# First-layer index heads of a hybrid attention step: six logit buffers of their own, output chunks split later, a shorter first search step

**Profile.** The page is one execution under the profiler, slowest core; times in us unless marked ns, Lnnn a source line. Parts: engine busy times, 40 slices in busy tenths (PEclk is TensorE's granted clock), DMA queues, the critical chain, the costliest instruction groups (busy, mean ns, idle before and its releaser), DMA issues.

```text
span 760.5 us, 12210 instructions; the slowest of 8 cores (753.6 to 760.7 us)
## 1 busy us (share of the span) xinstructions
PE 700.3 (92%) x4458; PEld 592.6 (78%) x4458; DVE 511.3 (67%) x1021; ACT 413.8 (54%) x688; POOL 496.5 (65%) x507
## 2 busy tenths in 40 slices
PE   0989999999788989999999999999876899999998
PEld 0977646888466667888888888888655799999998
DVE  2776487998988942658666654546684389999642
ACT  4733355795596946544443434444297365565541
POOL 2568712617963830468888878878644188999894
PEclk9999999999899979999999999999996799999999
DMA  8945800009001300545546345564322156776681
GB/s 229 266 173 162 298 1 0 29 20 319 1 1 56 112 1 2 187 167 199 188 173 214 118 151 173 190 226 148 117 67 102 57 195 225 252 264 201 198 246 61
DMA packets 21627, 110.09 MB, mean 145 GB/s; under 512 B 2880, under 2 KB 5184, under 8 KB 12480
## 3 DMA queue, kind: packets, MB, share of 16 engines
q1 hardware_dynamic: 19552, 107.68, 42.8%
q10 hardware_dynamic: 2016, 1.64, 0.6%
HBM read 107.02 MB, written 2.29 MB: 144 GB/s over the span
## 4 chain that ended last, share of the span: by engine, by line
PE 67%; DVE 10%; ACT 8%; POOL 5%; issue 3%; DVEq 0%; POOLq 0%; ACTq 0%
PE s_banks L827 14%; PE bank L827 14%; PE s_banks L828 7%; PE bank L828 7%; PE s_banks L751 3%; PE bank L796 3%; DVE flags L1387 3%; PE bank L779 2%; POOL w_lo L407 2%; PE bank L653 2%; PE s_banks L674 2%; PE s_banks L826 2%; PE s_banks L676 2%; PE s_banks L675 2%; ACT w_hi L402 2%
## 5 line engine op out<-in xcount | busy, mean ns | idle before, releaser
L407 POOL TENSOR_TENSOR w_lo<-raw,w_hi 128x320 fp32r<-128x320 f32 (+5 forms) x327 | 349.3, 1096 | 138.9 <-ACT w_hi L402 137.8
L402 ACT ACTIVATE w_hi<-raw 128x2048 fp32r<-128x2048 f32 (+3 forms) x102 | 175.3, 1719 | 153.0 <-PE s_banks L826 64.7
L407 DVE TENSOR_TENSOR w_lo<-raw,w_hi 128x768 fp32r<-128x768 f32 (+5 forms) x93 | 115.1, 1238 | 39.3 <-ACT w_hi L402 39.2
L827 PE MATMUL s_banks<-xg_hl,w_hi 128*128 128x512 f32 (+1 forms) x420 | 131.7, 371 | 1.9 <-DVE x L1693 1.9
L828 PE MATMUL s_banks<-xg_hl,w_lo 128*128 128x256 f32 (+1 forms) x420 | 108.8, 259 | 0.0
L827 PE MATMUL bank<-h_hl,w_hi 128*128 128x512 f32 (+1 forms) x336 | 103.6, 372 | 0.0
L674 PE MATMUL s_banks<-w_hi,act_hi 128*128 128x512 f32 (+1 forms) x192 | 74.9, 390 | 17.5 <-POOL w_lo L407 17.3
L827 PEld LDWEIGHTS s_banks<-xg_hl,w_hi 128*128 128x128 f32 x420 | 79.0, 188 | 10.2 <-issue 2.0
L828 PE MATMUL bank<-h_hl,w_lo 128*128 128x256 f32 (+1 forms) x336 | 87.0, 259 | 0.0
L828 PEld LDWEIGHTS s_banks<-xg_hl,w_lo 128*128 128x128 f32 x420 | 79.7, 190 | 1.3
L675 PE MATMUL s_banks<-w_hi,act_lo 128*128 128x512 f32 (+1 forms) x192 | 71.5, 372 | 0.0
(11 more groups left out here) (210 smaller groups left out, 1479.6 us busy)
## 6 DMA issues: line engine op xcount, KB each, us to landing
raw<-in_w SPq DMA_DIRECT2D x66, 1024.0 KB, 5.9
raw<-in_w SPq DMA_DIRECT2D x32, 704.0 KB, 4.6
x_stage<-in_x_slots SPq DMA_DIRECT2D x8, 512.0 KB, 8.4
raw<-in_w SPq DMA_DIRECT2D x2, 656.0 KB, 11.8
consts<-in_consts SPq DMA_DIRECT2D x1, 1033.5 KB, 14.7
bias<-in_bias SPq DMA_DIRECT2D x1, 1028.0 KB, 7.5
score<-in_a_mask SPq DMA_DIRECT2D x1, 1024.0 KB, 4.8
kT_b<-in_cache_b_kT SPq DMA_DIRECT2D x1, 1024.0 KB, 10.7
```

The costliest lines, as they stand in the source:

```text
L402: act.activation(w_hi[i % RING][:, 0:w], raw[i % RING][:, 0:w], ACT.Copy).then_inc(hi_made, 1)
L407: return eng.tensor_tensor(w_lo[i % RING][:, c0:c1], raw[i % RING][:, c0:c1], w_hi[i % RING][:, c0:c1].bitcast(F32), ALU.subtract)
L827: pe.matmul(out[:, 0:2 * n], hi, x_hl[:, :, 0:n], start=first, stop=False)
```

**Old kernel.**

| | us |
|---|---|
| time before, median of 3 runs | 766.97 |
| lowest and highest of the 3 | 765.91, 768.48 |
| the profiled execution, its own time | 762.55 |
| its span on the slowest core (core 0) | 760.7 |
| spans of the other cores | 753.6 to 760.5 |

**Task.**

```python
rel = relu(einsum('btnd,bsd->btns', iq, ik))
score = where(admissible, einsum('btns,btn->bts', rel, iw), -inf)
sel_score, sel = top_k(score, topk)                  # A: keep topk keys of each query
logits = einsum('btkgd,btskd->btkgs', qg, k[sel]) * HEAD_DIM ** -0.5
out = einsum('btkgs,btskd->btkgd', softmax(logits), v[sel])
x = x + concat([out_a, out_b]) @ w_out               # then x + swiglu(rmsnorm(x))
```

**Modification.** Three edits, all in the attention of layer 0. The A heads get a region of their own, `L_index`, with six buffers of 1024 columns; it lies over `bias` and `band_mask`, which B has done with by then, and over part of `L`. A head m of A now waits for head m - 6, and the first six (m = 16 to 21) for those B heads whose buffers lie under theirs: 12 for the first four, 14 and 15 for the next two. The output chunks are split in steps 8, 9, 12 and 13 in place of 8, 9, 10 and 11. DVE's search items of the steps 0 to 5 become 1, 5, 6, 6, 5, 5 in place of 5 each (of which step 5 had only 3 left); their sum is the same, and from step 6 on nothing moves.

```diff
--- before.py
+++ after.py
@@ -132,7 +132,7 @@
 HALO_ITEMS = len(SEARCH)
 SEARCH += [("take_over", 0, None)] + bits_of(0, False, range(OWN_LATE - 1, -1, -1)) + finals_of(0)
 ITEMS_AFTER = {12: 4, 13: 4, 14: 6, 15: 3, **{u: 10 for u in range(16, 22)}, 22: 3, 23: 3, 24: 3}
-ITEMS_AT_STEP = [5] * 8 + [6] * 4
+ITEMS_AT_STEP = [1, 5, 6, 6, 5, 5, 5, 5] + [6] * 4
 
 OWN_SEARCH = [("count", True, b) for b in range(15, -1, -1)] + [("floor", None, None), ("distance", None, None)]
 OWN_SEARCH += [("count", False, b) for b in range(15, OWN_LATE - 1, -1)]
@@ -262,7 +262,7 @@
         kT_c, v_c = z("kT_c", [P, 3, P], 96), z("v_c", [P, 3, P], 97.5)
 
         bias, band_mask = z("bias", [P, 8, NB], 24), z("band_mask", [P, 2, 640], 33)
-        L = z("L", [P, 3 * 1024], 38)
+        L, L_index = z("L", [P, 3 * 1024], 38), z("L_index", [P, 6 * 1024], 24)
         added = [z(f"added{i}", [P, 640], kb) for i, kb in enumerate((102, 76, 58, 55, 104.5))]
         PT = z("PT", [P, 2048], 50)
         inv, y = z("inv", [P, 8, HD], 58), z("y", [P, 512], 60)
@@ -350,10 +350,10 @@
 
         def logits_of(job, n, h):
 
-            if job.kind == "C":
-                c = 1024 * (n % 3) + 256 * h
-            else:
-                c = 640 * ((2 * n + h) % 4) if job.kind == "B" else 1024 * ((2 * n + h) % 3)
+            if job.kind == "A":
+                c = 1024 * ((2 * n + h - 2 * PLANS[0].first[2]) % 6)
+                return L_index[:, c:c + job.width]
+            c = 1024 * (n % 3) + 256 * h if job.kind == "C" else 640 * ((2 * n + h) % 4)
             return L[:, c:c + job.width]
 
         def added_of(m):
@@ -364,7 +364,10 @@
 
             job, s = plan.jobs[plan.steps[n][0]], asem[0]
             m, b_heads = 2 * n + h, 2 * plan.first[2]
-            before = m - 4 if job.kind == "B" else max(m - 3, b_heads - 1)
+            if job.kind == "B":
+                before = m - 4
+            else:
+                before = max(m - 6, b_heads + (-4, -2, -1)[min(2, max(0, m - b_heads - 3))])
             if before >= 0:
                 eng.wait_ge(s.pt_mm, plan.probs_moved(before // 2, before % 2))
 
@@ -547,7 +550,7 @@
 
         def out_chunk_at(layer, n):
 
-            k = n - PLANS[0].first[2]
+            k = {8: 0, 9: 1, 12: 2, 13: 3}.get(n, -1)
             if layer:
                 k = -1 if n % 2 else n // 2
             return OUT[layer] + k if 0 <= k < RING else None
```

**Outcome.** The kernel now needs 1.0% less time.

The changed kernel took 759.0 us, the median of four runs (756.98 to 762.28), against 767.32 for the kernel before on the same chip; the ratio is 0.9899 with a 95% interval of 0.9864 to 0.9933. The forecast was 759.9. The profiled execution was the longest of the four, 762.28. In some executions of the runs further down one die ran at a lower clock and took longer; the ratios leave these out, the times in us do not.

A forecast was written before the change was run, and what follows sets the result against it. DVE, starting late, was taken to pace the A steps, then PE behind `logits(13)`, slowed by a clock fall on core 0. Core 2, 759.0 - 5.4 = 753.6, sets the end; 766.97 - 7.1 = 759.9 us, range 755.5 to 765.0.

The forecast's parts named there:

- The start of the A steps: With six buffers, DVE's first A logits wait for head 12, not 15, and start 2.96 us earlier, no less than 2.3.
- The finals: The own tile's scan, choose and mask on DVE, without POOL splitting beside them, fall from 6.33 to 4.47 us.
- PE's 5.4 us a core: PE starts `logits(13)` 4.8 us earlier and its second half no longer waits, 0.6 more: 5.4 us on every core.
- The end of DVE's waits for buffers in steps 13 to 15: These waits are on no path, as PE is full there, so their end brings nothing.
- The second split: ACT's 1.95 us chunk split in step 13 meets a wait like the first split's and costs nothing.
- The clock behind `logits(13)`: Core 0's 10.2 us at clock 0.50 behind the 2.16 us wait vanish, gaining 4.27 us; core 5 the same.
- The items: Search items moved behind step 1's logits start `logits(2)` 1.97 us earlier; 0.4 us remain at step 6, counted as nothing.
- The fall behind `logits(7)`: PE's 3.0 us wait before `logits(7)` may lower the clock, bringing the products of step 8 up to 2.2 us later.
- The sum: Core 2 becomes slowest at 753.6; span falls 7.1 us, the profiled execution becomes 755.4 and the median 759.9.
- the first rival: DVE stays last before step 12 as finals stay long; `logits(13)` gains 2.96 us, its clock fall remains: 764.0; chance 0.25.
- go into the clock: Rival: finals stay long and the wait before `logits(7)` sets off a 10.2 us fall: some 767, no change; chance 0.08.
- the low clock behind `logits(7)`: Rival of a slower kernel: clock stays low from B to A, 0.53 for 25 us, losing 11.8: 771.7; chance 0.04.

The follow-up runs named there:

- the third set: Four runs on one chip beside the kernel before (762.34 us): all three edits 754.72, old items 755.22, six items earlier 749.03, old buffers 759.61.
- the first (items alone): The new table of search items alone, on the kernel before (762.67 us on that chip): 760.12 us, ratio 0.9979.
- the second set: Four runs on one chip beside the kernel before (776.39 us): all three edits 766.12, old items 769.79, three items earlier 766.63, six items earlier 764.46.

**Why the prediction was right, and where it was not.**

In its main lines it was right: buffers and chunks give the gain, each by the wait or the contention that was named for it. That the median agrees to 0.9 us is in part luck, as terms missed both ways and the profiled execution did not end where it was said to end.

**The start of the A steps.** Right in kind. The first A logits stopped waiting for transposes. The lead was put at 2.96 us, no less than 2.3; buffers and chunks with the old items give 45.6 to 46.5 us behind `logits(0)` in the third set, against 48.1 to 48.6 before, so about 2.4. Most of what is missing is a wait for the products of step 8, 0.38 to 0.40 on six of these cores. The prediction had them "there or all but there", which fails where the clock is low for longer (0.89 to 2.04 on six cores of the changed kernel).

**The finals.** 4.31 us measured, 4.47 predicted, and the chunk move alone does it, so the 6.33 were not the operations' own. By the Trainium skill, page SBUF — State Buffer, section "SBUF: two separate sides", GpSimd's operations and those of VectorE that need the shared port pair lock each other out of it for a whole instruction. The trace agrees in step 5 of the changed kernel, where the choose at 225.14 took 2.01 us beside POOL's work, and 1.15 in the earlier trace rows; and POOL's eight pieces, 13.94 us beside the finals, take 4.96 and 4.97 for four each now.

**PE's 5.4 us a core.** The sum held, its parts less so. Core 3 compares like with like, since it ran 10.2 us at 1.2 GHz in both traces: its attention went from 105.33 to 99.86, 5.47 us. `logits(13)` starts 5.1 us earlier (4.8 predicted) and 0.4 is gained behind it (0.6 predicted). Five terms missed and all but cancelled. The first stands in PE's rows of core 3, `logits(10)` before, and two waits of the changed kernel:

```profile
244.87 2.64 PE L751 MATMUL s_banks<-kT_a,qT_a 64*128 64x512 f32 x8
```

```profile
243.59 0.90 PE L782 MATMUL bank<-consts,L_index 128*128 128x128 f32 x6 [0.65 <-ACT y L1105]
...
250.18 0.41 PE L782 MATMUL bank<-consts,L_index 128*128 128x128 f32 x2 [0.84 <-ACT PT L1099]
```

- PE was to have no wait from `logits(8)` to `logits(14)`. Three are left there: 0.65 and 0.84 for ACT, which are new, and 0.50 of DVE's ahead of `logits(12)`. In return the products of steps 9 to 11 took 2.78, 2.64 and 2.69 with a half-wait in them and take 1.78 each, 2.8 us that the sum did not have.
- The products of step 12 were to fall from 2.99 to 2.56, 0.43 of the sum. They keep 2.99.
- The second half of `logits(13)` was to stop waiting (0.56 us). It did not: 3.12 before, 3.13 after.
- The end of DVE's waits for buffers in steps 13 to 15 was to "bring nothing". It brings 1.1 us, since `logits(14)` and `logits(15)` at 2.56 held a wait in their second halves and take 1.99 without it. The prediction had read 2.56 as the full-speed duration.
- The second split, in step 13, was to meet a wait like that of the first and cost nothing. It makes the transposes behind it 0.7 us longer (1.53, a wait of 0.57 and 0.63 for the 2.06 of a whole row). The 3.0 us of room were those of the first split; at the place of the second, ahead of the copies of step 14, ACT of core 7 had less before than the 1.95 of a split:

```profile
277.44 2.06 ACT L1096 ACTIVATE PT<-bank 128x512 f32<-128x512 f32 x4 [1.50 <-PE bank L779]
```

**The clock behind `logits(13)`.** The fall is gone on cores 0 and 5, as predicted: their attention is 10.2 and 11.7 us shorter, 9.7 predicted. That core 2 would get nothing from falls of its own was wrong. It had run at a low clock for 6.8 us between 240 and 250, in its A steps, and there the clock is now 1.00; its attention is 7.3 us shorter, not 5.4, and its span 748.2 instead of the 753.6 that was to set the end.

**The items.** Counted at nothing. That holds in the third set, misses 1.6 us in the first (items alone) and 3.7 in the second. That the step-1 edit ends PE's wait ahead of `logits(2)` is right; the fall of the clock near it comes on cores 0 to 3 all the same (on core 0 at 200.0, ahead of these products). The fall behind `logits(7)`, kept in the range at up to 2.2 us, did come, on all eight cores of the changed kernel.

**The sum.** The median came out 0.9 us under the forecast, but not along its last step. The profiled execution was to become 755.4 and is 762.28: core 7's late start, 11.0 us later than before, took back more than its attention had gained (7.1), and cores 4 to 7 then ran at 0.94 to 0.96 from 320 to 520 us, where all had 1.00 before. That a fall of the clock somewhere else sets the end was one of the prediction's signs of being wrong, and the middle of cores 4 to 7 comes near it. Nor did the slowest and the fastest core come closer: 748.2 to 760.5, after 753.6 to 760.7; only their attention did. In the second set the change is worth 10.2 us and in the third 7.4, where 7.1 were predicted.

**The rivals.** With the finals left long, the first rival gave a gain of 3 us, as the fall behind `logits(13)` was to remain. The run with the buffers alone shows its condition (6.35 us, 2.17 us of wait) and 5.9 us of gain: 1.1 of it are the half-waits of the last two steps, and only one core has the fall although the wait stayed. The gain did not go into the clock, and the low clock behind `logits(7)` ended before `logits(8)`, on core 7 half a us behind its start.

What stays open is why one and the same wait of some 2.17 us ahead of `logits(13)` is followed by a fall on two of eight cores before, on one with the buffers alone, and on all eight with the items alone.

**What to carry to other kernels.**

A product that takes longer than its fellows of the same shape may hold a wait inside it, which no list of waits shows; look for the shortest duration of that shape in the whole trace before you call any of them full speed. Where two edits may end the same loss, their gains alone can add up to more than they give together (10.9 against 9.2 us here), so measure each with the other in place. And where one engine sets the pace, only its idle time and its contention are to be had: the search items that were shifted among DVE's busy steps moved waits about, those put into its idle time gave another 5.3 us on one chip, and 1.5 on another, which is not clear of the noise.

**What the runs showed of the hardware.**

There is a level of the granted clock between the two that the forecast reckoned with. In the changed kernel's profile cores 4 and 5 ran stretches behind the attention of layer 0 at 0.81 (core 5):

```profile
364.00:376.00 12.00, 12.00 (x62) 10.68 (x61) 6.51 (x12) 4.43 (x7) 9.65 (x11) 0.81 0.60 176
```

The kernel before has 1.00 on core 5 from 362 to 408. On the chip of the second set this level takes up much more: core 0 of the changed kernel has a mean of 0.88 from 320 to 520, 129 of the 200 us at 0.81, and 1.00 on the chip of the third set. The kernel before takes 776.39 and 762.34 us there. Core 0 in the second set:

```profile
320.00:520.00 200.00, 199.82 (x1065) 176.90 (x1064) 107.93 (x182) 83.15 (x99) 150.29 (x174) 0.88 0.48 164
```

By the Trainium skill, page TensorE: Matmul & The Clock Gate, Part 1, section "Seeing it yourself", trn2 has such a third state at 13/16 of the clock, which a peak-current limit sets for a whole die. The rows agree in the level, 0.81, and in that it goes by the die: from 362 to 408 us, counted from each core's own start, all of cores 4 to 7 have 0.88 and all of cores 0 to 3 have 1.00. That a current limit sets it no run here can show.
